# Normalised keys held once and transposed in pairs of token tiles, with another order of events and loads

## What was changed

Keys are written once to the natural buffer, so two groups of 64 fill 128 columns; one transpose turns them, and two tiles (a pair) share a bank and one event `tr`. The high parts of the two groups then lie on partitions 0 to 63 and 64 to 127, and are copied by two instructions of 64 partitions by 256; the low part of each group is written to the other half of the partitions, by two instructions too. The buffer has six slots instead of four. The compressed keys are held once likewise. All three lists are new. The cores of the lists' diff, and the rest in full:

```diff
@@ ORDER
...
-norm.sm.6 kc.0 norm.sm.7 tr.sm.6 tr.qi.0 tr.sm.7 rest.kc.0 low.pool.KC.1 low.pool.KC.2 score.0 score.1 score.2
-high.act.KS score.3 kc.1 low.dve.KS.0 score.4 low.dve.KS.1 score.5 kc.2 out.kc.0 out.kc.1 rt.sm.7 high.act.QB0
-low.pool.KC.3 low.pool.QB0.0 score.6 score.7 low.pool.QB0.1 search low.pool.QB0.2 kc.3 out.kc.2 qb.0 bit.30
-low.pool.QB0.3 bit.29 out.kc.3 rt.up.0 ks.0 up.0 rt.up.1 bit.28 high.act.QB1 bit.27 ks.1 low.dve.QB1.0 norm.ks.0
-high.act.QA0 cmp bit.26 low.pool.QA0.0 norm.up.0 bit.25 up.1 low.dve.QB1.1 bit.24 tr.ks.0 add bit.23 low.pool.QA0.1
-low.pool.QA0.2 rt.up.2 bit.22 tr.up.0 up.2 low.pool.QA0.3 bit.21 norm.ks.1 bit.20 norm.up.1 ks.2 norm.ks.2 gate.0
-cmpout qb.1 rows.qb.0 bit.19 rt.up.3 bit.18 rt.up.4 high.dve.QA1 norm.up.2 qa.0 up.3 low.dve.QA1.0 tr.up.1 ks.3
-tr.ks.1 norm.ks.3 low.dve.QA1.1 high.dve.Z0 low.dve.Z0.0 norm.up.3 tr.qb.0 up.4 rt.up.5 bit.17 ks.4 low.dve.Z0.1
-tr.kc.0 tr.up.2 bit.16 norm.ks.4 tr.ks.2 norm.up.4 qa.1 bit.15 ks.5 tr.up.3 low.dve.Z1.0 up.5 low.dve.Z1.1 high.act.Z1
...
-bit.2 tr.kw.2 bit.1 kw.6 tr.kw.1 norm.kw.5 low.pool.Z3.1 kw.7 rt.kw.6 rt.kw.7 norm.kw.6 norm.kw.7 tr.kw.3 z.2 bit.0
-tr.kw.5 tr.qa.0 tr.kw.7 select.0 z.3 tr.kw.6 low.pool.Z3.2 tr.z.0 tr.z.1 low.pool.Z3.3
+high.dve.KC sm.6 tr.sm.0 tr.sm.4 tr.sm.5 sm.7 tr.sm.3 pos tr.qi.1 norm.sm.6 tr.qi.0 norm.sm.7 low.pool.KC.0 kc.0
+tr.sm.6 tr.sm.7 rest.kc.0 low.pool.KC.1 sigmoid score.0 low.pool.KC.2 score.1 out.kc.0 rt.sm.6 score.2 score.3 kc.1
+high.act.KS low.dve.KS.0 score.4 score.5 high.act.QB0 out.kc.1 low.dve.KS.1 rt.sm.7 low.pool.KC.3 low.pool.QB0.0
+score.6 score.7 low.pool.QB0.1 low.pool.QB0.2 kc.2 search kc.3 qb.0 out.kc.2 low.pool.QB0.3 rt.up.0 bit.30 bit.29 ks.0
+bit.28 out.kc.3 up.0 high.act.QB1 bit.27 ks.1 rt.up.1 norm.ks.0 cmp norm.up.0 low.dve.QB1.0 bit.26 bit.25 up.1
+high.act.QA0 low.dve.QB1.1 add up.2 bit.24 bit.23 rt.up.2 low.dve.QA0.0 norm.ks.1 bit.22 rows.qb.0 bit.21
+low.dve.QA0.1 bit.20 norm.up.1 ks.2 cmpout norm.ks.2 bit.19 bit.18 rt.up.3 qb.1 high.dve.QA1 tr.ks.0 gate.0 norm.up.2
+qa.0 up.3 low.dve.QA1.0 low.dve.QA1.1 ks.3 high.dve.Z0 tr.qb.0 tr.up.0 low.pool.Z0.0 up.4 norm.ks.3 rt.up.4 norm.up.3
+bit.17 low.pool.Z0.1 ks.4 qa.1 low.pool.Z0.2 bit.16 tr.kc.0 low.pool.Z0.3 rt.up.5 norm.ks.4 norm.up.4 ks.5 bit.15
+tr.ks.1 tr.up.1 low.dve.Z1.0 low.dve.Z1.1 up.5 high.act.Z1 norm.ks.5 bit.14 rows.qb.1 norm.up.5 z.0 bit.13 ks.6
...
+bit.1 kw.7 rt.kw.6 tr.kw.1 low.pool.Z3.0 low.pool.Z3.1 rt.kw.7 tr.kw.0 low.pool.Z3.2 norm.kw.5 norm.kw.6 norm.kw.7 z.2
+bit.0 low.pool.Z3.3 tr.kw.2 select.0 tr.qa.0 z.3 tr.z.0 tr.z.1 tr.kw.3
@@ LOADS
-x.0 eye x.1 x.2 c.SM x.3 small x.4 x.5 c.QI0 x.6 c.QI1 x.7 x.8 cmp_small causal c.KC c.QB0 c.KS cmp_weights c.QB1
+x.0 eye x.1 x.2 c.SM x.3 small x.4 x.5 c.QI0 x.6 c.QI1 x.7 cmp_small x.8 c.KC c.QB0 c.KS causal cmp_weights c.QB1
@@ ATTENTION
-qk.0 qk.1 qk.2 dscale.0 pscale.1 high.act.O0 qk.3 pscale.2 qk.4 qk.5 t.0 low.pool.O0.0 tv.1 low.pool.O0.1 dscale.3
-pscale.4 low.pool.O0.2 qk.6 qk.7 pv.0 t.2 pscale.5 select.1 t.3 qk.8 low.pool.O0.3 pscale.7 dscale.6 t.4 qk.9 select.2
...
+qk.0 qk.1 qk.2 dscale.0 qk.3 pscale.1 pscale.2 qk.4 high.dve.O0 qk.5 t.0 t.1 low.pool.O0.0 low.pool.O0.1 low.pool.O0.2
+dscale.3 qk.6 qk.7 pscale.4 pv.0 pscale.5 t.2 pv.1 select.1 low.pool.O0.3 t.3 t.4 pscale.7 qk.8 dscale.6 qk.9
...
@@ -318,15 +317,15 @@
         causal, ties_to, x_res = o_causal[:, :], o_causal[:, :], o_xres[:, :]
         selmask = sb("selmask", [P, L], BF16)
 
-        N_NAT = 4
+        N_NAT = 6
         nat = sb("nat", [P, N_NAT, 2 * P])
         pick = sb("row_picker", [P, NR * P // 2])[:, :].bitcast(BF16).rearrange("p (r h j) -> p r h j", r=NR, h=HG)
         o_small = sb("small_sb", [P, N_SMALL])
         wup, gain, rows, seen, bgate = (o_small[:, SMALL[n]] for n in ("wup", "gain", "rows", "seen", "bgate"))
         eye = sb("eye", [P, P])[:, :]
         ones = sb("ones", [1, P])
-        o_kc = sb("kc_nat", [HD, NG, 2, HD])
-        kc = o_kc[0:N_C, :, :, :]
+        o_kc = sb("kc_nat", [HD, NG, HD])
+        kc = o_kc[0:N_C, :, :]
         vc = sb("vc", [N_C, NG, HD])
         kcT = sb("kcT", [P, NG, HD])
         junk = sb("junk", [P, 2, P], BF16)
@@ -597,11 +596,18 @@
 
             return [hq[:, part] if n == XQ_AT else h_tile(n - (n > XQ_AT), part) for part in range(2)]
 
+        def pair_of(n):
+
+            return [(n[0], 2 * n[1] + b) for b in range(2)]
+
+        def tr_of(norm):
+            return turn_of["tr", norm if norm[0] == "sm" else (norm[0], norm[1] // 2)]
+
         def key_dst(unit):
             kind, t = unit
             if kind == "kc":
                 return kcT[:, :, :]
-            return {"ks": ksT, "kw": kwT, "up": kaT}[kind][:, :, t * P:(t + 1) * P]
+            return {"ks": ksT, "kw": kwT, "up": kaT}[kind][:, :, 2 * t * P:2 * (t + 1) * P]
 
         block = ctx.enter_context(nc.Block())
 
@@ -715,7 +721,7 @@
                 pool.wait_ge(s_wlo_pool, POOL_PIECES * LOW_POOL.index(c) + piece + 1)
 
             link(nc.gpsimd.memset(minus_half[:, :], -0.5))
-            nc.gpsimd.memset(o_kc[:, :, :, :], 0.0).then_inc(s_ncst, 1)
+            nc.gpsimd.memset(o_kc[:, :, :], 0.0).then_inc(s_ncst, 1)
             pool.wait_ge(s_ncst, 1)
             for what, n in order:
                 if what == "root_x":
@@ -742,8 +748,7 @@
                     pool.wait_ge(s_ta, act_read((what, n)))
                     link(root(ssq_c[0:N_C, :], HD))
                     r = ssq_c[0:N_C, :].unsqueeze(2).to_broadcast([N_C, NG, HD])
-                    link(nc.gpsimd.tensor_tensor(kc[:, :, 0, :], kc[:, :, 0, :], r, ALU.mult))
-                    nc.gpsimd.tensor_tensor(kc[:, :, 1, :], kc[:, :, 1, :], r, ALU.mult).then_inc(s_kcn, 1)
+                    nc.gpsimd.tensor_tensor(kc, kc, r, ALU.mult).then_inc(s_kcn, 1)
                     pool.wait_ge(s_kcn, 1)
                 elif what == "q_rows":
 
@@ -794,7 +799,7 @@
 
             def free_nat(n):
                 if n >= N_NAT:
-                    act.wait_ge(s_tp, turn_of["tr", norms[n - N_NAT]] + 1)
+                    act.wait_ge(s_tp, tr_of(norms[n - N_NAT]) + 1)
 
             def unit_out(u):
                 kind, a = units[u]
@@ -850,8 +855,7 @@
                 else:
                     free_nat(n)
                     for g in range(NG):
-                        last = nc.scalar.activation(nat[:, n % N_NAT, g * P:(g + 1) * P].rearrange("p (two d) -> p two d", two=2),
-                                                    bank[:, g * HD:(g + 1) * HD].unsqueeze(1).to_broadcast([P, 2, HD]),
+                        last = nc.scalar.activation(nat[:, n % N_NAT, g * HD:(g + 1) * HD], bank[:, g * HD:(g + 1) * HD],
                                                     ACT.Copy, scale=ssq[:, n % N_NAT, g:g + 1])
                 last.then_inc(s_ue, 1)
 
@@ -891,10 +895,11 @@
                     last = nc.scalar.activation(zT[:, a, :, :], bank.rearrange("p (h t) -> p h t", h=HG), ACT.Copy)
                 else:
                     dst = key_dst(unit)
-                    w = dst.shape[2]
-                    src = bank.rearrange("p (m t) -> p m t", m=4)[:, 0:2, 0:w]
-                    g = {"kc": G_KC, "ks": G_KS, "kw": G_KW, "up": G_KA}[kind]
-                    last = nc.scalar.activation(dst.bitcast(F32R), src, ACT.Copy, scale=gain[:, g:g + 1])
+                    col = {"kc": G_KC, "ks": G_KS, "kw": G_KW, "up": G_KA}[kind]
+                    for g in range(NG):
+                        own = slice(g * HD, (g + 1) * HD)
+                        last = nc.scalar.activation(dst[own, g, :].bitcast(F32R), bank[own, 0:dst.shape[2]], ACT.Copy,
+                                                    scale=gain[own, col:col + 1])
                 last.then_inc(s_ta, 1)
 
             def score_out(h):
@@ -929,8 +934,7 @@
                 src = turn_bank(k)[0:N_C, :]
                 for g in range(NG):
                     squares(src[:, g * HD:(g + 1) * HD], ssq_c[0:N_C, g:g + 1])
-                for two in range(2):
-                    nc.scalar.activation(kc[:, :, two, :], src[:, 0:P].rearrange("p (g d) -> p g d", g=NG), ACT.Copy)
+                nc.scalar.activation(kc, src[:, 0:P].rearrange("p (g d) -> p g d", g=NG), ACT.Copy)
                 nc.scalar.activation(vc[:, :, :], src[:, P:2 * P].rearrange("p (g d) -> p g d", g=NG), ACT.Copy)\
                   .then_inc(s_ta, 1)
 
@@ -1049,11 +1053,13 @@
                     last = nc.vector.tensor_tensor(lo.bitcast(F32R), bank.rearrange("p (h t) -> p h t", h=HG), hi,
                                                    ALU.subtract)
                 elif unit in key_trs:
-                    g = {"kc": G_KC, "ks": G_KS, "kw": G_KW, "up": G_KA}[kind]
-                    keys = key_dst(unit)[HD:P]
-                    src = bank[HD:P, :].rearrange("p (m t) -> p m t", m=4)[:, 0:2, 0:keys.shape[2]]
-                    last = nc.vector.scalar_tensor_tensor(out=keys.bitcast(F32R), in0=src, scalar=gain[HD:P, g:g + 1],
```

(56 more changed lines are left out.)

## The program it belongs to

```python
def rms_norm(x, g):
    xf = x.astype(jnp.float32)
    y = xf * lax.rsqrt(jnp.mean(xf * xf, axis=-1, keepdims=True) + EPS)
    return (y * g.astype(jnp.float32)).astype(x.dtype)

def dsa_attention(q, k, v, q_idx, k_idx, w_idx, bias_a):        # per block of queries
    dots = jnp.einsum('bqhd,bsd->bqhs', qi, k_idx) * IDX_SCALE
    score = jnp.einsum('bqh,bqhs->bqs', wi, jax.nn.relu(dots))
    score = jnp.where(s_pos <= t, score, NEG_INF)
    _, sel = lax.top_k(score, 256)
    logits = q . k[sel] * ATTN_SCALE + bias; o = softmax(logits) @ v[sel]

def reference(x, rel_bias, norm_g, w_in, ...):                  # x (1, 1024, 1024), one layer
    h = rms_norm(x, norm_g)
    (q_a, c_kv, q_idx, k_idx, w_idx, z_a, q_b, k_cmp, v_cmp,
     k_slc, v_slc, k_win, v_win, g_b, z_b) = split(h @ w_in)
    k_a, v_a = split(rms_norm(c_kv, kv_norm_a) @ w_kv_up_a)
    q_a, k_a, q_b = rms_norm of each head (64 wide)
    o_a = dsa_attention(q_a, k_a, v_a, q_idx, k_idx, w_idx, bias_a)
    k_c = rms_norm(compress(k_cmp, cmp_pos_k, w_cmp_k1, w_cmp_k2)); v_c = compress(v_cmp, ...)
    k_s = rms_norm(k_slc); k_w = rms_norm(k_win)                # 2 groups of 64
    o_b = gate0 * attend(q_b, k_c, v_c) + gate1 * attend(q_b, k_s, v_slc) \
        + gate2 * attend_window_512(q_b, k_w, v_win)            # gates = sigmoid(g_b + b_gate_b)
    y = concat([o_a * silu(z_a), o_b * silu(z_b)])
    return x + y @ w_out
```

## Where the time went without the edit

| what | us |
|---|---|
| median of 3 runs (lowest to highest) | 257.02 (256.14 to 258.15) |
| the profiled execution's own time | 256.31 |
| its span on the slowest core | 254.4 |
| spans of the eight cores | 250.0 to 254.4 |
| TensorE busy | 237.6 (93%) |
| VectorE busy | 193.2 (76%) |
| ScalarE busy | 160.1 (63%) |
| GpSimd busy | 131.8 (52%) |

### One profiled run, no edit

One profiled execution on the slowest core, in us unless ns is written; L12 is line 12 of the kernel. 1 busy time (PEld: TensorE's weight loads), 2 busy tenths in 40 slices (PEclk: granted clock), 3 DMA queues, 4 the chain that ended last, 5 costly groups with the idle time before them and its releaser, 6 DMA issues.

```text
span 254.4 us, 5188 instructions; the slowest of 8 cores (250.0 to 254.4 us)
## 1 busy us (share of the span) xinstructions
PE 237.6 (93%) x1850; PEld 211.7 (83%) x1852; DVE 193.2 (76%) x397; ACT 160.1 (63%) x488; POOL 131.8 (52%) x161
## 2 busy tenths in 40 slices
PE   8999999999999997999899899998696898989995
PEld 3799999997888996999899799998484686658975
DVE  0378975724755979993999999999989889797442
ACT  2576993565587277674599489755886648557110
POOL 0338378390007311983438477664098998974100
PEclk9999999999999999799999999999989999999999
DMA  6999531333000690026053820499920002400002
GB/s 207 266 335 346 196 100 66 133 95 106 4 0 0 219 274 5 3 76 254 10 180 147 243 91 3 78 215 216 359 103 1 0 3 77 171 4 4 0 0 85
DMA packets 16556, 29.72 MB, mean 117 GB/s; under 512 B 1169, under 2 KB 13329, under 8 KB 15506
## 3 DMA queue, kind: packets, MB, share of 16 engines
q1 hardware_dynamic: 16528, 29.38, 37.8%
q10 hardware_dynamic: 2, 0.00, 0.0%
HBM read 28.86 MB, written 0.52 MB: 115 GB/s over the span
## 4 chain that ended last, share of the span: by engine, by line
PE 51%; DVE 32%; DMA 7%; issue 6%; ACT 3%; DVEq 0%; ACTq 0%
PE ps L1300 15%; DVE selmask L1067 10%; PE ps L1296 9%; DMA w_raw<-in_w_chunks 7%; PE ps L1380 4%; DVE w_low L1025 4%; PE ps L1470 4%; PE ps L1259 3%; PE ps L1420 3%; PE ps L1482 3%; PE ps L1340 3%; PE ps L1455 2%; PE ps L1427 2%; DVE topk_state L1088 1%; PE ps L1386 1%
## 5 line engine op out<-in xcount | busy, mean ns | idle before, releaser
L714 POOL TENSOR_TENSOR w_low<-w_raw,w_high 128x512 fp32r<-128x512 f32 x36 | 51.0, 1417 | 26.6 <-ACT w_high L793 20.4
L1300 PE MATMUL ps<-w_high,ht_parts 128*128 128x256 f32 (+1 forms) x384 | 51.9, 289 | 0.0
L1300 PEld LDWEIGHTS ps<-w_high,ht_parts 128*128 128x128 f32 x384 | 48.1, 196 | 0.3
L1067 DVE TENSOR_SCALAR_CACHE_REDUCE selmask<-score,topk_state 128x1024 bf16<-128x1024 f32 x33 | 44.0, 1333 | 0.9
L780 ACT ACTIVATE junk<-ps 128x64 bf16<-128x64 f32 (+2 forms) x74 | 17.0, 249 | 20.2 <-PE ps L1300 20.0
L683 POOL TENSOR_SCALAR ssq<-ssq 128x1 f32<-128x1 f32 (+2 forms) x24 | 8.3, 347 | 39.6 <-ACT va L814 22.1
L1300 PE MATMUL ps<-w_low,ht_parts 128*128 128x256 f32 (+1 forms) x192 | 26.7, 282 | 1.2 <-DVE w_low L1025 1.2
L793 ACT ACTIVATE w_high<-w_raw 128x2048 fp32r<-128x2048 f32 (+1 forms) x12 | 22.9, 1912 | 6.2 <-DMA w_raw<-in_w_chunks 6.2
L1300 PEld LDWEIGHTS ps<-w_low,ht_parts 128*128 128x128 f32 x192 | 24.6, 194 | 1.4 <-DVE w_low L1025 1.4
L1013 DVE SCALAR_TENSOR_TENSOR x_in<-x_in,cmp_buffers,g_bcast 128x1024 f32<-128x1024 f32 x9 | 13.0, 1447 | 14.9 <-POOL cmp_buffers L684 14.7
L684 POOL TENSOR_TENSOR ssq<-ssq,minus_half 128x1 f32<-128x1 f32 (+2 forms) x24 | 20.9, 869 | 2.5
(11 more groups left out here) (196 smaller groups left out, 541.9 us busy)
## 6 DMA issues: line engine op xcount, KB each, us to landing
w_raw<-in_w_chunks SPq DMA_DIRECT2D x16, 1024.0 KB, 8.1
x_in<-in_x SPq DMA_DIRECT2D x8, 512.0 KB, 12.1
attention<-in_lines SPq DMA_DIRECT2D x8, 256.0 KB, 7.6
w<-in_w_cmp SPq DMA_DIRECT2D x1, 1024.0 KB, 6.0
wo_raw<-in_w_chunks SPq DMA_DIRECT2D x1, 1024.0 KB, 5.5
w_raw<-in_w_narrow SPq DMA_DIRECT2D x1, 896.0 KB, 9.9
attention<-in_lines SPq DMA_DIRECT2D x4, 192.0 KB, 7.2
x_in<-in_xq SPq DMA_DIRECT2D x1, 512.0 KB, 11.9
```

Of the source, the lines that this page charges most:

```text
L714: nc.gpsimd.tensor_tensor(lo.bitcast(F32R), raw, hi, ALU.subtract).then_inc(s_wlo_pool, 1)
L1067: link(nc.vector.tensor_scalar(selmask[:, :], score, at, start, op, ALU.add, accum_out=into))
L1300: last = mm(bank[:, 0:w.shape[1]], h.bitcast(F32R), w, start=begin, stop=end)
```

## Expected

TensorE and VectorE were taken as nearly full from 95 to 168 us, with VectorE binding. Its end, 178.15 - 2 - 2.46 + 0.98, comes some 3.5 us earlier: 257.0 - 3.5 = 253.5 us, 250.3 to 256.8 in 8 of 10 cases.

## On the chip

Slower: a run takes 0.66% more time than it did.

The changed kernel takes 258.39 us in the median of 12 runs (the kernel before 256.49 us in 12 runs beside them); the ratio is 1.0066, with a 95% interval of 1.0041 to 1.0092. A second measurement on another chip gave 1.0057 (1.0025 to 1.0089). The ratios leave out executions with a die at a lower clock or more than 1.5% above the fastest of their kernel, here two of 266.82 and 265.87 us, so they can differ from the quotient of the medians. So the kernel became slower by about 0.6%, where 1.4% faster was forecast. In the executions whose profiles are shown, the slowest core took 256.5 us after and 254.4 us before; the eight cores lie between 251.1 and 256.5 us after, between 250.0 and 254.4 us before.

What follows compares the result with a forecast made beforehand.

Steps and rivals of the forecast that it cites:

- the load of QA1 would come about 2 us earlier: Before the attention: ScalarE evicts the compression sums before splitting QA0, so QA1's weights, awaited 3.92 us by VectorE, load about 2 us earlier.
- TensorE would lose its wait at the compression: Near 99 us: TensorE waits while ScalarE splits QA0 for 1.79 us; evicting first would bring qb.1 about 2 us earlier.
- 2.46 us of VectorE's work would fall away with Z0's low part: VectorE from QA1 to the attention: Z0's low parts go to GpSimd, 2.46 us less; two key low parts add 0.98 us.
- 2.6 us of key transposes fall away on TensorE: TensorE before the attention: 24 key transposes of 0.11 us go, 2.6 us, so it could end near 173.5 and keep up.
- the attention counts as zero: In the attention VectorE gets the high part of O0, about 1.2 us, and gives away six scalings; counted as zero.
- The forecast for the other side: Engines wait for each other, TensorE loses 4 us before 178 us; with 2 us lost in the attention, 259.0; slower 0.07.

## Review

### Why the prediction was wrong

**The main cause.** The new lists lose at two places, and either place put back alone brought the kernel to the time of the one before. One is the attention. Its new list lets the selection steps on VectorE run into weight splits on GpSimd when a core's clock stays low for longer at the start of the attention. The attention then takes 73.5 to 74.4 us and not 70.9, and the slowest of eight cores sets the time. On the slowest core about 1.5 of its 3.3 us arise where four selection steps take 7.96 us and not 5.59; that the two engines block each other there is read from instructions that overlap, and no run took the overlap away by itself. With only the old attention list put back, the changed kernel took 254.89 us (ratio 0.9998, 0.9977 to 1.0019, against 1.0066 and 1.0057 for the change), and on none of its eight cores the attention took over 71.9 us. The other lies ahead of it: two evictions of the compressed keys' projections stand one unit too late in ScalarE's queue. VectorE then waits 2.9 us for the high part of weights QB1 (before 0.9 to 1.7), and the stretch from the search to the attention takes 93.8 us on cores at full clock (before 92.1 in the median). With these two alone put back it took 92.3 to 92.4 us on half of the cores, and the ratio was 0.998 (0.9946 to 1.0014). The runs do not rank the two places. With the evictions put back, the slowest core of the profile (252.1 us) still had an attention of 73.9 us; both put back together were not tried.

**That the load of QA1 would come about 2 us earlier and shorten the stage: the step that failed first.** The forecast took a wait of 3.92 us on VectorE for a fact of the kernel. It was one of the slowest core, behind a stretch at the lower clock; on five of the eight cores of the same execution VectorE did not wait for QA1 at all. There was nothing to win on the typical core. Nor did anything come earlier there. Counted from the start of the search (the score's change of sign), and on cores at full clock, the unit that frees the load (`qb.1`) ended after 25.3 us (before 22.4 to 23.2), and VectorE took up QA1 after 32.5 us (before 29.6 to 30.8), 1.7 to 2.9 us later. Ahead of it stand now the longer wait for QB1 and the low part of QA0.

**That TensorE would lose its wait at the compression, about 2 us: the wait went, the sum was wrong.** The wait was 1.80 us on the slowest core but 0.59 to 1.35 us on the six cores at full clock. (The row of 1.79 us that the forecast read as ScalarE's split of QA0 is marked "issue"; the split itself took 1.91 us on that core, behind a wait of 1.43 us for QA0's transfer.) That wait is gone. But the same list put in 1.67 us of waiting for the evictions, at the unit `ks.1`, and 0.90 us for the compressed hidden values. The forecast counted the waits that went and looked at no queue for waits that came.

**That 2.46 us of VectorE's work would fall away with Z0's low part: wrong balance.** The low part of QA0 came to VectorE in its stead, 2.46 us as well. The forecast named only the part behind QA1's load, and let the other vanish in idle time that five of eight cores did not have. Even behind that load, from VectorE's cast of QA1 to the attention, 61.3 us passed on the cores at full clock, and 61.8 on three cores of before that waited for nothing: 0.5 us less, where 1.5 were forecast. Nor does less work on VectorE help by itself: with the evictions put back and QA0's low part given to GpSimd too, VectorE was idle for 9.2 us and not 5.5, and the stretch from the search to the attention became 1.0 us longer; on one core TensorE waited 1.7 us for GpSimd.

**That 2.6 us of key transposes fall away on TensorE: they did, and it shortened nothing.** With pairs of tiles alone and the old lists, TensorE's idle time from search to attention grew to 4.7 to 5.4 us at full clock (before 1.9 to 4.0 us), the stretch got no shorter, and the kernel was slower (ratio 1.0049, 1.0026 to 1.0072). TensorE waits longer at three places, on one core compared: for the compression (1.09 us, before 0.59), for the last pairs' low parts (1.65, before 0.80) and ahead of the compressed keys' logits (2.11, before 1.11). Behind the wait at the compression four of eight cores fell to the lower clock, before two.

**That the attention counts as zero: right on the typical core, wrong for the metric.** It took 70.9 us and not 71.4 there, but 74.2 us on the slowest core. In the second profile of the changed kernel five of eight cores took 73.9 to 74.4 us.

**The clock.** The forecast for the other side had TensorE losing 4 us to queues that wait for each other; it named no loss of clock. In the changed kernel five of eight cores lost 1.7 us of clock (a mean of 0.57 over 4 us, or 0.72 over 6) right behind the 1.67 us of waiting. With 16 unused matmuls in that gap, none of eight did. The Trainium skill, page "TensorE: Matmul & The Clock Gate", section "What's actually happening", says that activity releases a gate which otherwise passes half of the pulses. By that rule a filled gap keeps 2.4 GHz, and here it did. The ratio fell by only 0.2% (1.0036 and 1.0057, with intervals that overlap), and six of eight cores then took the longer course in the attention.

### What to carry to other kernels

Read a wait that a forecast rests on from several cores: what only the slowest shows may be the trace of its own low clock, and no change of order wins it. When an in-order list is rewritten, go through each engine's queue for work that now stands behind something later, as these two evictions of 1.56 us did; and do not count time saved on one of two equally full engines until the other's work is cut as well. Where eight cores run and the slowest counts, look for stretches with two courses, and look at what a list does at the moved starting times that a low clock gives.

### What the runs showed of the hardware

- A gap of 1.67 us on TensorE was followed by a stretch at the lower clock on two to five of eight cores; on the others the clock stayed. The low stretches found there and at the start of the attention were 3.4 us long at 1.2 GHz, losing 1.7 us, or 6.8 us, losing 3.4.
- Beside GpSimd's subtraction of 128x512 f32 (1.27 us), VectorE's 128x1024 comparison to bf16 took 1.84 us and not 0.87, its f32 one 1.82 and not 0.81, its scan 3.0 and not 2.29. Where GpSimd's started 0.11 us behind the f32 one, VectorE's took 0.81 us and GpSimd's 1.83.
- Closing a gap early does not have to help later: of the eight profiled cores of the changed kernel with a low clock near 94 us, two took the longer course in the attention; of the eight that had none, four did, and with the gap filled six of eight. With the evictions put back one of eight did, as in the first profile of the changed kernel. Why a core's clock stays low for longer near 180 us stays open.
